# Transposed powers and inverses of the RWKV triangle by VectorE's 32x32 block transposes

**Trace summary.** How to read it: one execution, slowest core, us unless ns; L and a number is a source line. 1 busy time by engine, 2 the same in 40 slices (tenths; PEclk the granted TensorE clock), 3 DMA queues, 4 the chain that set the end, 5 groups by cost and what they waited for, 6 DMA issues and landing times.

```text
span 1579.5 us, 33484 instructions
## 1 busy us (share of the span) xinstructions
PE 1532.5 (97%) x14426; PEld 1266.6 (80%) x14426; DVE 894.6 (57%) x1651; ACT 695.7 (44%) x1268; POOL 120.6 (8%) x86
## 2 busy tenths in 40 slices
PE   7999999899999999999999999999999999999998
PEld 6787867779789797897887677888887888888887
DVE  3658364656474574842245998433246677777323
ACT  5543264563352633524234998423235333333222
POOL 0004000002230322302000000000000000000000
PEclk9999989999999999999999999999999999999999
DMA  6322212431020110206312000223332323323231
GB/s 222 108 81 81 93 41 100 158 107 37 16 68 11 54 36 17 67 11 149 80 54 80 2 2 2 94 83 104 107 134 93 107 81 107 105 83 107 77 121 70
DMA packets 110978, 124.40 MB, mean 79 GB/s; under 512 B 21320, under 2 KB 94664, under 8 KB 110448
## 3 DMA queue, kind: packets, MB, share of 16 engines
q1 hardware_dynamic: 107904, 114.85, 23.1%
q10 hardware_dynamic: 2928, 7.41, 1.4%
HBM read 118.04 MB, written 4.21 MB: 77 GB/s over the span
## 4 chain that ended last, share of the span: by engine, by line
PE 84%; DVE 9%; ACT 5%; issue 2%; POOL 0%; DMA 0%; DVEq 0%; SPq 0%; ACTq 0%; POOLq 0%
PE bank L807 80%; PE bank L817 4%; ACT arena L1487 3%; DVE arena L2098 2%; DVE arena L2095 2%; DVE weights_lo L2095 1%; ACT L1487 1%; DVE arena L2102 1%; ACT weights_hi L1487 1%; DVE arena L2270 1%; DVE arena L2462 0%; DVE extra L2095 0%; DVE arena L2188 0%; DMA arena<-in_x 0%; ACT extra L1487 0%
## 5 line engine op out<-in xcount | busy, mean ns | idle before, releaser
L1487 ACT ACTIVATE arena<-bank 128x512 f32<-128x512 f32 (+3 forms) x415 | 225.3, 569 | 554.4 <-PE bank L807 528.0
L2095 DVE TENSOR_TENSOR weights_lo<-weights,weights_hi 128x1024 fp32r<-128x1024 f32 (+1 forms) x190 | 239.3, 1260 | 304.6 <-ACT weights_hi L1487 297.4
L807 PE MATMUL bank<-h_hi,weights_hi 128*128 128x512 f32 (+1 forms) x1008 | 400.8, 398 | 4.1 <-DVE h_lo L2098 1.9
L807 PE MATMUL bank<-h_lo,weights_hi 128*128 128x512 f32 (+1 forms) x1008 | 393.9, 391 | 0.0
L807 PE MATMUL bank<-h_hi,weights_lo 128*128 128x512 f32 (+1 forms) x1008 | 393.9, 391 | 0.0
L807 PE MATMUL bank<-arena 64*64 64x64 f32 (+6 forms) x7746 | 344.0, 247 | 14.7 <-DVE arena L2098 5.9
L807 PEld LDWEIGHTS bank<-arena 64*64 64x64 f32 (+3 forms) x7746 | 281.0, 140 | 68.2 <-issue 57.2
L1487 ACT ACTIVATE weights_hi<-weights 128x1024 fp32r<-128x1024 f32 (+1 forms) x190 | 200.1, 1053 | 172.3 <-PE bank L807 169.5
L807 PEld LDWEIGHTS bank<-h_hi,weights_hi 128*128 128x128 f32 (+1 forms) x1008 | 189.9, 188 | 50.8 <-issue 6.9
L807 PEld LDWEIGHTS bank<-h_hi,weights_lo 128*128 128x128 f32 (+1 forms) x1008 | 189.9, 188 | 40.6
L807 PEld LDWEIGHTS bank<-h_lo,weights_hi 128*128 128x128 f32 (+1 forms) x1008 | 190.0, 188 | 37.5
(11 more groups left out here) (172 smaller groups left out, 1628.2 us busy)
## 6 DMA issues: line engine op xcount, KB each, us to landing
weights<-in_w_in SPq DMA_DIRECT2D x39, 1024.0 KB, 5.3
weights<-in_ffn_up SPq DMA_DIRECT2D x22, 1024.0 KB, 5.1
weights<-in_ffn_down SPq DMA_DIRECT2D x10, 1024.0 KB, 5.0
weights<-in_w_out SPq DMA_DIRECT2D x8, 1024.0 KB, 5.0
weights<-in_w_in SPq DMA_DIRECT2D x16, 256.0 KB, 4.4
weights<-in_w_branch_rwkv SPq DMA_DIRECT2D x4, 1024.0 KB, 5.2
weights<-in_w_branch_nsa SPq DMA_DIRECT2D x4, 1024.0 KB, 5.2
weights<-in_w_in SPq DMA_DIRECT2D x5, 512.0 KB, 3.7
```

What stands on the lines that cost most here:

```text
L807: return pe.matmul(o, w, x, start=first, stop=last)
L1487: return act.activation(o, i, f, **kw)
L2095: return dve.tensor_tensor(o, a, b, op)
```

**Old kernel.**

- time, median of three: 1584.03 us
- profiled execution, its own time: 1581.26 us
- its span: 1579.5 us
- TensorE busy: 1532.5 us (97%)
- VectorE busy: 894.6 us (57%)
- ScalarE busy: 695.7 us (44%)
- GpSimd busy: 120.6 us (8%)
- chain that ended last, TensorE's share: 84%
- mean granted clock of TensorE: 0.992

**Reference program.**

```python
def step(state, inp):
    r_t, w_t, k_t, v_t, a_t, b_t = inp
    sa = jnp.einsum('bhvk,bhk->bhv', state, a_t)
    state = (state * w_t[:, :, None, :] + sa[..., None] * b_t[:, :, None, :]
             + v_t[..., None] * k_t[:, :, None, :])
    return state, jnp.einsum('bhvk,bhk->bhv', state, r_t)
```

**Change tried.** The powers' transposes (`pb`), the first inverse (`mx`) and its update (`mz`) are no longer products on TensorE. VectorE makes them by `transpose`, which transposes each 32x32 block where it stands; it does so for the transposed starting block `ba` too, so the `gram` jobs leave that part out: for each head two matmuls with 128 columns become one with 64 and one with 128. ScalarE's read of a power's bank now waits for VectorE's transpose out of the same bank. The job `bonus` is moved behind the first powers. Some buffers move.

```diff
-        gram = view(at, TT, 4, 256)
-        pw_even, invt, inv, mid = (view(at + 4096 + 1024 * n, TT, 4, DH) for n in range(4))
+        gram, ba = view(at, TT, 4, 192), view(at + 3072, TT, 4, DH)
+        pw_even, invt, e_late, inv = (view(at + 4096 + 1024 * n, TT, 4, DH) for n in range(4))
+        mid = view(3072, TT, 4, DH)
...
# TensorE
-                                    ins = mm(ps(j)[z, at_:at_ + P], src[both[x], n, tok], a_r[both[x], n, c, :, z])
+                                    if m:
+                                        ins = mm(ps(j)[z, at_:at_ + P], src[both[x], n, tok], a_r[both[x], n, c, :, z])
+                                    else:
+                                        ins = mm(ps(j)[z, at_:at_ + DH], src[both[x], n, tok], a_r[both[x], n, c, 1, z])
...
+                for g in range(2):
+                    pe.wait_ge(sem("powers_turned"), 6 * q + g + 1)
+                    pair_of_tiles(J[q, "pa", g, 0], g, ba, pw_even)
                 by_head(J[q, "bonus"], t1_q)
-                for g in range(2):
-                    pe.wait_ge(sem("powers_started"), 2 * q + g + 1)
...
-                    pair_of_tiles(J[q, "pa", g, 0], g, ba, pw_even)
-                    pair_of_tiles(J[q, "pb", g, 0], g, pw_even, ba)
                 for g in range(2):
                     wait_read(pe, J[q, "pa", g, 0])
-                    wait_read(pe, J[q, "pb", g, 0])
+                    pe.wait_ge(sem("powers_turned"), 6 * q + g + 3)
                     pair_of_tiles(J[q, "pa", g, 1], g, pwt, pw_odd)
-                    pair_of_tiles(J[q, "pb", g, 1], g, pw_odd, pwt)
...
-                    turned(J[q, "mx", g], g, invt)
...
-                    pair_of_tiles(J[q, "mz", g], g, mid, inv)
...
# ScalarE
+                        if lev < 2:
+                            act.wait_ge(sem("powers_turned"), 6 * q + 2 * lev + g + 3)
                         to_pair(J[q, "pa", g, lev], g, pw_even if lev == 1 else pw_odd)
...
-                    to_pair(J[q, "mx", g], g, inv)
...
# VectorE
-                        read(j, tt(gram[:, c, x:4:2, :], ps(j).rearrange("p (n s) -> p n s", n=2), over(m_gram, 2),
+                        read(j, tt(gram[:, c, x:4:2, :], ps(j)[:, 0:384].rearrange("p (n s) -> p n s", n=2), over(m_gram, 2),
                                    ALU.mult))
+                    if c >= 2:
+                        g = c - 2
+                        dve.wait_ge(sem("powers_started"), 2 * q + g + 1)
+                        dve.transpose(flat(ba, g), flat(pw_even, g)).then_inc(sem("powers_turned"), 1)
...
-                    read(j, dve.tensor_copy(pwt[:, 2 * g:2 * g + 2].rearrange("p c h x -> p (c h x)"), ps(j)))
+                    dve.transpose(flat(pwt, g), ps(j)).then_inc(sem("powers_turned"), 1)
...
+                def turn_inverse(j, g):
+
+                    wait_read(dve, j)
+                    dve.transpose(flat(inv, g), flat(invt, g)).then_inc(sem("inv_turned"), 1)
...
+                    turn_inverse(J[q, "pd", g, 3], g)
...
-                    wait_read(dve, J[q, "mx", g])
-                    sum_into(J[q, "mz", g], g, inv)
                 for g in range(2):
-                    wait_read(dve, J[q, "my", g, 0])
+                    turn_inverse(J[q, "my", g, 0], g)
```

More of the change, by code:

```diff
@@ L228, in build_program @@
         masks_at = at
-        m_gram, m_low, m_blk = view(at, 256), view(at + 256, DH), view(at + 320, DH)
+        m_gram, m_low, m_blk = view(at, 192), view(at + 256, DH), view(at + 320, DH)
         m_e, m_one = view(at + 384, 2, DH), view(at + 512, DH)
@@ L244, in build_program @@
         s_all = s_all.rearrange("p a b c v -> p (a b c v)").rearrange("p (m n v) -> p m n v", n=2, v=DH)
-        ba, br, ka, kr = (gram[:, :, :, n * DH:(n + 1) * DH] for n in range(4))
+        br, ka, kr = (gram[:, :, :, n * DH:(n + 1) * DH] for n in range(3))
         r_q, k_q, v_q, lw_q, b_q, pm_q, pi_q, pp_q, av_q, kk_q, t1_q, t2_q = (
@@ L250, in build_program @@
         x_a, w_a = view(0, TT, 4, P), view(2048, TT, 4, P)
-        e_m = [view(2048 + 1024 * m, TT, 4, DH) for m in range(2)]
+        e_m = [view(2048, TT, 4, DH), e_late]
         at += 8192
@@ L426, in build_program @@
             twice(q, "tv")
-            job(q, "bonus")
-            for lev, kinds in enumerate((("pa", "pb"), ("pa", "pb", "pd"), ("pa", "pd"))):
+            for lev, kinds in enumerate((("pa",), ("pa", "pd"), ("pa", "pd"))):
                 for g in range(2):
@@ L431, in build_program @@
                         job(q, kind, g, lev)
+                if lev == 0:
+                    job(q, "bonus")
             for g in range(2):
@@ L435, in build_program @@
             for g in range(2):
-                job(q, "mx", g)
                 job(q, "mu", g, 0)
@@ L440, in build_program @@
                 job(q, "my", g, 0)
-                job(q, "mz", g)
             for g in range(2):
@@ L1101, in pair_of_tiles @@
                 fill(j, ins)
[L1103 to L1111, removed]
             def rwkv_out(q):
@@ L1178, in _ @@
                         for m, src in enumerate((b_h, k_h)):
-                            at_ = 256 * n + P * m
+                            at_ = 192 * n + DH * m
                             for x in range(2):
@@ L1189, in _ @@
                     transposes(J[q, "tv", n], [v_q[:, n, c * P:(c + 1) * P] for c in range(TT)])
+                for g in range(2):
+                    pe.wait_ge(sem("powers_turned"), 6 * q + g + 1)
+                    pair_of_tiles(J[q, "pa", g, 0], g, ba, pw_even)
                 by_head(J[q, "bonus"], t1_q)
                 for g in range(2):
-                    pe.wait_ge(sem("powers_started"), 2 * q + g + 1)
-                    for c in (2 * g, 2 * g + 1):
-                        for x in range(2):
-                            wait_read(pe, J[q, "gram", c, x])
-                    pair_of_tiles(J[q, "pa", g, 0], g, ba, pw_even)
-                    pair_of_tiles(J[q, "pb", g, 0], g, pw_even, ba)
-                for g in range(2):
                     wait_read(pe, J[q, "pa", g, 0])
-                    wait_read(pe, J[q, "pb", g, 0])
+                    pe.wait_ge(sem("powers_turned"), 6 * q + g + 3)
                     pair_of_tiles(J[q, "pa", g, 1], g, pwt, pw_odd)
-                    pair_of_tiles(J[q, "pb", g, 1], g, pw_odd, pwt)
                     pe.wait_ge(sem("inv_started"), 2 * q + g + 1)
@@ L1208, in _ @@
                     wait_read(pe, J[q, "pa", g, 1])
-                    wait_read(pe, J[q, "pb", g, 1])
+                    pe.wait_ge(sem("powers_turned"), 6 * q + g + 5)
                     pair_of_tiles(J[q, "pa", g, 2], g, pwt, pw_even)
@@ L1217, in _ @@
                     pair_of_tiles(J[q, "pd", g, 3], g, pw_odd, invt)
+                    for c in (2 * g, 2 * g + 1):
+                        for x in range(2):
+                            wait_read(pe, J[q, "gram", c, x])
                     pair_of_tiles(J[q, "x0", g], g, ka, v_by_head)
@@ L1228, in _ @@
                 for g in range(2):
-                    wait_read(pe, J[q, "mx", g])
+                    pe.wait_ge(sem("inv_turned"), 4 * q + g + 1)
                     wait_read(pe, J[q, "mu", g, 0])
                     pair_of_tiles(J[q, "my", g, 0], g, inv, mid)
-                    pair_of_tiles(J[q, "mz", g], g, mid, inv)
                 for g in range(2):
@@ L1237, in _ @@
                 for g in range(2):
+                    pe.wait_ge(sem("inv_turned"), 4 * q + g + 3)
                     wait_read(pe, J[q, "mu", g, 1])
-                    wait_read(pe, J[q, "mz", g])
                     pair_of_tiles(J[q, "my", g, 1], g, inv, mid)
@@ L2045, in _ @@
                 for g in range(2):
[L2046 to L2050, removed]
+                    pool.wait_ge(sem("powers_turned"), 6 * q + g + 1)
+                    pool.tensor_tensor(part(invt, g), part(ba, g), over(m_one, 8), ALU.add).then_inc(sem("inv_started"), 1)
                 wait_full(pool, J[q, "tv", 1])
                 for m in range(2):
+                    if m:
+                        wait_full(pool, J[q, "bonus"])
                     for g in range(2):
@@ L2514, in _, with flat @@
                                m_low.unsqueeze(1).unsqueeze(1).broadcast_to([P, TT, 2, DH]), ALU.mult))
+                def flat(t, g):
+                    return t[:, 2 * g:2 * g + 2].rearrange("p c h x -> p (c h x)")
                 for c in range(TT):
@@ L2518, in _, with turn_power @@
                         wait_full(dve, j)
-                        read(j, tt(gram[:, c, x:4:2, :], ps(j).rearrange("p (n s) -> p n s", n=2), over(m_gram, 2),
+                        read(j, tt(gram[:, c, x:4:2, :], ps(j)[:, 0:384].rearrange("p (n s) -> p n s", n=2), over(m_gram, 2),
                                    ALU.mult))
-                def transposed_power(g, lev):
-                    j = J[q, "pb", g, lev]
-                    wait_full(dve, j)
```

(26 more changed lines are left out.)

**Effect.** Run time went down by 1.3%.

The changed kernel takes 1560.16 us, the median of four runs (1558.86 to 1565.18), against 1582.99 us for the four of the kernel before: a ratio of 0.9868, with a 95% interval of 0.9855 to 0.9881, about 21 us less.

What follows compares the result with a forecast made beforehand. TensorE was taken to bound the stage. Removed jobs save 30 us, waits give back about 2.2 us a quarter, 9 us in all: 21 us net, 1584 - 21 = 1563 us, range 1555 to 1573 us.

Steps and rivals of the forecast that it cites:

- The removed jobs, 0.93 us each and 30 us in all: TensorE's queue in the inversion: eight jobs fewer per quarter (four `pb`, two `mx`, two `mz`), 7.5 us each quarter, 30 us in four.
- A transpose costs what the copy cost.: VectorE's ten transposes of 512 elements per quarter: each priced as the copy it replaces, 0.69 us.
- The way to 1628 us: Rival: fp32 block transposes out of PSUM cost 3 us each, adding 16 us a quarter; slower overall was given 0.04.
- The milder case: A transpose on VectorE takes twice a copy's length; the time would still be about 1573 us; no chance of its own.
- A wait of 1.4 us opens before the first power and 0.6 us before the second.: TensorE at the first powers: waits for VectorE's masked reads and transposes, 1.4 us, then another 0.6 us.
- 0.2 us at the next level, behind VectorE's mean of v.: Next level of powers: VectorE's mean of v delays the transpose ScalarE waits for, some 0.2 us.
- The narrower `gram` saves little, and a wait eats it.: `gram` matmuls on TensorE: narrowing saves little, lost in a wait that opens behind them; no size given.
- Everything else covered.: Elsewhere in the inversion: the other half, `bonus`, `x0` or `ta` covers the chain of transpose and copy.

**Why the prediction was right.**

The forecast was 1563 us (1555 to 1573), 21 us less than the 1584 us known then; measured were 1560.16 us and a ratio of 0.9868 [0.9855, 0.9881], also 21 us less. The main cause of the outcome is the time of the eight jobs per quarter, each 16 pairs of 64x64 operands, that left TensorE's queue: with eight idle jobs put back there, and VectorE and ScalarE left as changed, the ratio rose from 0.9868 to 1.004, 27 us.

- **The removed jobs, 0.93 us each and 30 us in all, on a TensorE that was hardly idle.** Right. 27 us came back with idle jobs, which also cover a little waiting. With four of the eight made by TensorE again (the inverse and its update) 14 to 17 us came back, where 14 us were expected. That run's clock fell in quarter 3 (0.51 over ten microseconds), so its size is rough.
- **A transpose costs what the copy cost.** Right: 0.67 to 0.72 us for 128x512 in fp32, against 0.69 us for the copy out of PSUM. The Trainium skill, "Vector Engine (DVE) Microarchitecture Reference", section "The reshape front-end and per-opcode configuration", says that the transposing array keeps up one element per cycle per lane; the trace agrees in that a transpose is within 0.03 us of the copy of the same 512 elements out of PSUM. The way to 1628 us, block transposes of 3 us, thereby fell. The milder case, a transpose of twice the copy's length, was priced at 1573 us, which does not follow from the same count: seven on the chain at 0.69 us more each are 4.8 us a quarter and 19 us in all, 1582 us. It did not arise.
- **A wait of 1.4 us opens before the first power and 0.6 us before the second.** Right within 0.2 us in quarter 2. Counted as the forecast did, from the moment when the job before is over by its steady pace of 0.93 us, the first was 1.55 us (554.03 + 0.93 to 556.51) and the second 0.60 us (556.51 + 0.93 to 558.04); as idle time of TensorE they read 1.39 and 0.37 us. The forecast's own times for the second, six reads, a transpose, two reads and a transpose, add up to 568.5 and 0.7 us, not 568.4 and 0.6. Quarter 3 had the same two waits, quarter 0 a first one of 1.09 us. That these waits are the larger part of what is given back was shown: with `bonus`, 1.84 us of independent work, put ahead of the powers, 1.4 to 1.8 us went from the first part of three of the quarters, and the kernel was at 0.9842. Their origin is wider than the new transposes: with the starting block and the `gram` jobs (which fill the banks of VectorE's masked reads) made as before, the time stayed (0.9876), since the second half's power then waits as long for VectorE's eight wide bank reads.
- **0.2 us at the next level, behind VectorE's mean of v.** A miss in three quarters of four: nothing waited there in quarter 2, where the nine jobs behind `bonus` ran in 8.45 us, nor in quarters 0 and 3. The level behind needs the transpose and ScalarE's copy within the 3.7 us of four jobs, and had them. In quarter 1 TensorE waited 0.22 us for ScalarE there.
- **The narrower `gram` saves little, and a wait eats it.** Right in kind: in quarter 2 the masked products, `low` and `gram`, took 4.80 us in place of 4.99 us, with 0.80 us of waiting for a bank inside, where 0.17 us had been. The wait that ate the saving came ahead of the last `gram` jobs, not behind them.
- **Everything else covered.** Nearly: two jobs of 0.93 us left the second inversion round and its part of the quarter is 1.69 us shorter, so 0.18 us were given back.

In sum 2.2 us per quarter were forecast as given back; quarter 2 gave back 7.47 - 4.81 = 2.7 us, 0.28 us of it unexplained. The quarters differ, though. They won 6.5, 5.1, 4.9 and 6.0 us and so gave back 1.0, 2.4, 2.6 and 1.5 us, 7.5 us where 9 us were forecast, partly since the kernel before had waits of 0.65, 1.31 and 1.07 us in quarters 0, 1 and 3 that name no releaser, where the changed kernel had one of 2.15 us in quarter 1. Outside the inversion 1.6 us were lost. That these add up to the forecast's 9 us is luck.

The forecast left the clock out. The changed kernel's mean granted clock was 0.989 in four runs and 0.987 in five, and the kernel before had 0.992 in sixteen and 0.991 in nine. Single runs go with it: the changed kernel took 1559.73 us at a clock of 0.992 and 1567.21 us at 0.984, about 1 us for each 0.001. By that rate, and this is an estimate, the lower clock cost 3 to 4 us of the gain. Filling two thirds of the 1.4 us wait with idle matmuls gave a clock of 0.988, no clear change, and with `bonus` in its place the clock was 0.987 to 0.991. What lowers it is open.

**What to carry to other kernels.**

Where one engine's queue is full from end to end, a job moved off it is worth its pace in the queue (here 0.93 us, from one start to the next, not the 1.10 us of a row), minus the waits that open because there is less work to cover the other engines' hand-overs. Look for these at the first step, where the other engine still has a backlog of bank reads, and put a job with no dependence there: 1.84 us of it made three quarters of four 1.4 to 1.8 us shorter, and the kernel 4 us faster. A block transpose can stand in for a whole one only where the blocks off the diagonal are zero, as in the 16- and 32-wide diagonal blocks here.

**What the runs showed of the hardware.**

A VectorE transpose of 128x512 fp32 in blocks of 32x32 took 0.67 to 0.72 us in the changed kernel, with its source in PSUM or in SBUF. The copy of that size took 0.69 us out of PSUM; the only one from SBUF to SBUF in the trace took 0.42 us. So the transpose was free where it replaced a read of PSUM, and it need not be against a copy within SBUF.

TensorE's granted clock fell from 2.4 GHz (1.00) to 1.2 GHz (0.5) inside the inversion, where TensorE is nearly always busy. In the profiled execution of the changed kernel this was in quarter 1, behind the longest wait there, for which the profile names nobody; the eight transposes that last 1.09 us in quarter 2 last 1.97 us there:

```profile
460.20 1.19 PE L807 MATMUL bank<-arena 64*64 64x128 f32 x35 [2.15 <-issue]
461.31 1.97 PE L817 MATMUL bank<-const,arena 128*128 128x128 f32 x8
```

A wait at this place is older than the change: the kernel before has one of 1.31 us there,

```profile
465.26 1.31 PE L807 MATMUL bank<-arena 64*64 64x128 f32 x36 [1.31 <-issue]
```

and the one with eight idle jobs 1.90 us. With `bonus` ahead of the powers it was 2.45 us, and the clock was 0.83 in the ten microseconds behind it, as in the changed kernel:

```profile
460.48 1.63 PE L806 MATMUL bank<-arena 64*64 64x128 f32 x35 [2.45 <-issue]
462.05 1.97 PE L816 MATMUL bank<-const,arena 128*128 128x128 f32 x8
```

With the inverse made by TensorE again it was 2.16 us and no fall followed; the fall came in quarter 3 instead, behind waits of 0.81, 1.39 and 0.37 us (0.51 over ten microseconds, 4.7 us lost against quarter 2), and not in quarter 2, which had nearly the same waits:

```profile
658.00 1.15 PE L809 MATMUL bank<-arena 64*64 64x64 f32 x32 [1.39 <-DVE arena L2532]
659.52 1.93 PE L809 MATMUL bank<-arena 64*64 64x64 f32 x32 [0.37 <-DVE arena L2532]
```

In the profiled executions of the kernel before and of the one with eight idle jobs no ten microseconds between 350 and 700 us were below 1.00. The Trainium skill, "TensorE: Matmul & The Clock Gate", section "Part 1: The HAM clock gate", says that the gate follows how busy TensorE has been and that its effect differs from run to run of one kernel. The runs agree with the second: nine runs of the changed kernel had mean clocks from 0.984 to 0.992 and took 1567 to 1559 us. For the first they show the fall behind a wait in some quarters and none behind the same wait in others.
